# Keys and queries stored by residue, scans one per slot, divisions some slots later, the square of the decay on POOL

### Which function is being tuned?

```python
proj = x @ w_in[l] + b_in[l]
q, k, v, g_attn, u_lru, g_lru, gate_logits = jnp.split(proj, SPLIT_POINTS, axis=-1)
q, k = rope(q), rope(k)                       # 3 groups of 8 heads, 64 wide
for g, (window, dilation) in enumerate(((128, 1), (512, 4), (2048, 16))):
    # query t sees keys t - j*dilation, j = 0..128: positions regrouped by residue mod dilation,
    # bands of 128 queries against [previous block, current block]
    o_g, lse_g = dilated_band_attention(q[:, :, g], k[:, :, g], v[:, :, g], window, dilation)
attn = sum over g of softmax(lse)_g * o_g
y_a = (attn * silu(g_attn)) @ w_attn_proj
u = causal_depthwise_conv(u_lru, conv_w, conv_b)
log_a = -8 * sigmoid(gate_r(u)) * softplus(-lam)
a = exp(log_a)
h_t = a * h_(t-1) + sqrt(1 - exp(2 * log_a)) * (sigmoid(gate_i(u)) * u)      # scan
y_b = (h * silu(g_lru)) @ w_lru_proj
out = (sigmoid(gA) * y_a + sigmoid(gB) * y_b) @ w_out + b_out
x = layer_norm(alpha * x + out)
```

### Which lines change?

Keys and queries at dilations 4 and 16 are written grouped by residue by the rope sum, which reads its two inputs in that order; the scores then read contiguous columns. The square of the decay, exp(2 log a), is the product A*A on POOL and no longer a second exponential. Roots come a slot or so later, and of two scans one runs in the next slot. The last step of the divisions comes 0 to 2 slots later, the spread of the reciprocals one slot earlier for three of the four pairs. The eight loads of the recurrent projection's weights are issued in the last slots of the first stage. The two expressions with `len(WORDER) - 6` (33 here) give the buffers and waits of before.

```diff
--- before.py
+++ after.py
@@ -116,8 +116,8 @@
     _a = UNIT_AT[2] + 2 + 72 * (_t // 2) // 10 + 2 * (_t % 2)
     R_U[_a], R_C[_a + 2], R_G[_a + 4], R_X[_a + 5] = _t, _t, _t, _t
     if _t % 2:
-        _q = next((n for n in (_a + 6, _a + 7) if n + 1 not in POINT), _a + 6)
-        R_Q[_q], R_S[_a + 8] = _t, _t
+        _q = next((n for n in (_a + 7, _a + 8) if n + 1 not in POINT), _a + 7)
+        R_Q[_q], R_S[_a + 9] = _t, _t
 assert max(R_U) < UNIT_AT[9]
 for _t in range(32, 64):
     if _t % 2:
@@ -129,9 +129,9 @@
         _at = next(n for n, uk in POINT.items() if uk == (3 * _p + 2, 2 * _q + 3))
         _f = 4 * _p + _q
         if _p < 3:
-            FIN_G[_at + 1], FIN_R[_at + 4], FIN_W[_at + 5], FIN_B[_at + 8], FIN_M[_at + 11] = _f, _f, _f, _f, _f
+            FIN_G[_at + 1], FIN_R[_at + 4], FIN_W[_at + 5], FIN_B[_at + 7], FIN_M[_at + (13, 11, 12, 12)[_q]] = _f, _f, _f, _f, _f
         else:
-            FIN_G[_at], FIN_R[_at + 2], FIN_W[_at + 2], FIN_B[_at + 3], FIN_M[_at + 5] = _f, _f, _f, _f, _f
+            FIN_G[_at], FIN_R[_at + 2], FIN_W[_at + 2], FIN_B[_at + 3], FIN_M[NS + (10, 12, 13, 14)[_q]] = _f, _f, _f, _f, _f
 for _d in (FIN_G, FIN_R, FIN_W, FIN_B, FIN_M):
     assert len(_d) == 16
 
@@ -271,7 +271,7 @@
         t2 = [t12[:, 1536 + 512 * i:1536 + 512 * i + 512] for i in range(NT2)]
         tab = [tabs[:, 1024 * i:1024 * i + 1024] for i in range(NTAB)]
         wa = [bf(wA[:, 512 * i:512 * i + 512]) for i in range(NWA)]
-        wb = [wa[i] for i in (3, 4, 5, 0, 1, 2)] + [bf(tabs[:, 512 * i:512 * i + 512]) for i in range(4)]
+        wb = [wa[(len(WORDER) - 6 + i) % 6] for i in range(6)] + [bf(tabs[:, 512 * i:512 * i + 512]) for i in range(4)]
         wu = [AGv[:, 3, 1024 * i:1024 * i + 1024] for i in range(2)]
         UO = 8
 
@@ -621,8 +621,8 @@
                 d, ((s0, m0, p0, c0), (s1, m1, p1, c1)) = blocks(u, c)
                 step = 8 * u + c
                 off = 2048 // d
-                kcol = lambda hh, s, m: by_residue(KT[u % 2], d, s, off + m, off + m + 128)[64 * hh:64 * hh + 64]
-                qcol = lambda hh, s, m, cnt: by_residue(QT[u % 2], d, s, m, m + cnt)[64 * hh:64 * hh + 64]
+                kcol = lambda hh, s, m: KT[u % 2][64 * hh:64 * hh + 64, 4096 // d * s + off + m:][:, 0:128]
+                qcol = lambda hh, s, m, cnt: QT[u % 2][64 * hh:64 * hh + 64, 2048 // d * s + m:][:, 0:cnt]
                 if step:
                     pe.wait_ge(s_ex, step)
                 if c == 0:
@@ -901,8 +901,6 @@
                 A, M = RA[a_slot(t)], RM[a_slot(t)]
                 act.wait_ge(s_thr, t + 1)
                 act.activation(out=A, in_=M, func=AF.Exp, bias=col2(D_HSC + ch), scale=col2(D_HSC + ch)).then_inc(s_A, 1)
-                act.wait_ge(s_A, t + 1)
-                act.activation(out=M, in_=M, func=AF.Exp, bias=col2(D_SC1 + ch), scale=col2(D_SC1 + ch)).then_inc(s_M, 1)
 
             def roots(t):
                 act.wait_ge(s_M, t + 1)
@@ -952,6 +950,8 @@
                     read_conv(t - 1)
                 if i < 32:
                     read_u(t)
+                if 3 <= i < 34 and i % 2:
+                    roots(t - 2)
                 point(n)
                 if m is not None:
                     dc = m % 8
@@ -975,8 +975,6 @@
                 if 1 <= i < 33:
                     gate_curves(t - 1)
                     decays(t - 1)
-                    if i % 2 == 0:
-                        roots(t - 1)
                 o = i - 1 - LM - 8
                 if 0 <= o < 30 and o % 2:
                     normed(o // 2)
@@ -1013,8 +1011,15 @@
                 dve.wait_ge(s_t2, i + 1)
                 if u >= 2:
                     dve.wait_ge(s_S, 8 * (u - 1))
-                dst = QT[u % 2][:, c0:c0 + cols] if kind == "q" else KT[u % 2][:, c0 + (2048 if half == "m" else 0):][:, 0:cols]
-                dve.tensor_tensor(out=dst, in0=t1[i % NT1][:, 0:cols], in1=t2[i % NT2][:, 0:cols], op=ALU.add).then_inc(s_rope, 1)
+                d = dil(u)
+                dst, at = (QT[u % 2], c0) if kind == "q" else (KT[u % 2], c0 + (2048 if half == "m" else 0))
+                a, b = t1[i % NT1][:, 0:cols], t2[i % NT2][:, 0:cols]
+                if d == 1:
+                    dst = dst[:, at:at + cols]
+                else:
+                    dst = dst.rearrange("p (r m) -> p r m", r=d)[:, :, at // d:(at + cols) // d]
+                    a, b = (v.rearrange("p (m r) -> p r m", r=d) for v in (a, b))
+                dve.tensor_tensor(out=dst, in0=a, in1=b, op=ALU.add).then_inc(s_rope, 1)
 
             def accumulate(u, c):
                 step = 8 * u + c
@@ -1204,7 +1209,8 @@
                     taps(R_C[n - 1] // 4 + 1)
                 if n in R_S:
                     scan(R_S[n] - 1)
-                    scan(R_S[n])
+                if n - 1 in R_S:
+                    scan(R_S[n - 1])
                 if n in FIN_R:
                     invert(FIN_R[n])
                 if n in FIN_M:
@@ -1270,7 +1277,7 @@
                 if e >= NWB:
                     pool.wait_ge(*b_done(e - NWB))
                 elif e < 6:
-                    pool.wait_ge(*w_done(33 + e))
+                    pool.wait_ge(*w_done(len(WORDER) - 6 + e))
                 else:
                     pool.wait_ge(s_t2, N_ROPE)
                     pool.wait_ge(s_t1, N_ROPE)
@@ -1315,12 +1322,22 @@
                 pool.affine_select(out=p[:, :, 1, :], in_=p[:, :, 1, :], pattern=[[0, 4], [1, 128]], base=0, channel_multiplier=-1,
                                    compare_op=ALU.is_ge, fill=0.0).then_inc(s_mk, 1)
 
+            def load_wlp(kc):
+                pool.dma_start(out=WLP(kc), in_=wlp_d[kc]).then_inc(d_wlp, 16)
+
+            def square(t):
+                A, M = RA[a_slot(t)], RM[a_slot(t)]
+                pool.wait_ge(s_A, t + 1)
+                pool.tensor_tensor(out=M, in0=A, in1=A, op=ALU.mult).then_inc(s_M, 1)
+
             nextw, nextu = NWA, 1
             for n in range(NS):
                 if n - 2 in ROPE_OF:
                     times_sin(n - 2)
                 if n in POINT and POINT[n][1] < 8:
                     keep(*POINT[n])
+                if n - 1 in R_X:
+                    square(R_X[n - 1])
                 while nextw < len(WORDER) and WLAST[WORDER[nextw - NWA]] <= n - 2:
                     load_wa(nextw)
                     nextw += 1
@@ -1330,12 +1347,19 @@
                 if n == UNIT_AT[11] + 3:
                     for e in range(3):
                         load_wb(e)
+                if n == UNIT_AT[11] + 6:
+                    pool.wait_ge(s_pj, UNIT_AT[11] + 5)
+                    pool.wait_ge(s_up, 32)
+                if 0 <= n - UNIT_AT[11] - 6 < 8:
+                    load_wlp(n - UNIT_AT[11] - 6)
             for n in range(NS, NS + 2):
                 if n - 2 in ROPE_OF:
                     times_sin(n - 2)
             nextb = 3
             for i in range(32 + LM + 11):
                 n, m = NS + i, m_of(i - 1)
+                if 2 <= i < 34:
+                    square(30 + i)
                 if m is not None:
                     if m == 0:
                         pool.wait_ge(s_S, 96)
@@ -1350,11 +1374,6 @@
                 while nextb < len(BORDER) and used_in(nextb) <= i + 2:
                     load_wb(nextb)
                     nextb += 1
-                if i == 0:
-                    pool.wait_ge(s_pj, UNIT_AT[11] + 5)
-                    pool.wait_ge(s_up, 32)
-                if i < 8:
-                    pool.dma_start(out=WLP(i), in_=wlp_d[i]).then_inc(d_wlp, 16)
                 if i == 4:
                     pool.wait_ge(s_rope, N_ROPE)
                 if 4 <= i < 8:
```

### What did one profiled run look like?

One profiled execution on the slowest core, in us unless ns is written; L12 is line 12 of the kernel. 1 busy time (PEld: TensorE's weight loads), 2 busy tenths in 40 slices (PEclk: granted clock), 3 DMA queues, 4 the chain that ended last, 5 costly groups with the idle time before them and its releaser, 6 DMA issues.

```text
span 1154.4 us, 24825 instructions; the slowest of 8 cores (1142.0 to 1154.4 us)
## 1 busy us (share of the span) xinstructions
PE 1034.6 (90%) x7432; PEld 525.4 (46%) x7432; DVE 733.8 (64%) x1227; ACT 679.2 (59%) x891; POOL 531.0 (46%) x617
## 2 busy tenths in 40 slices
PE   4789999898997888999998998759999999999993
PEld 1465454545554453545455653214444444444441
DVE  1454467677556857667857567647677766677555
ACT  2216567687766757777625349846676766673221
POOL 5336445355242533435647554403334454455754
PEclk9899999899989998999998999979999999999998
DMA  9997342343313353233454427976966667646622
GB/s 153 202 203 172 80 113 80 86 124 105 85 60 82 92 101 113 84 79 105 111 131 150 101 49 116 155 128 105 212 113 104 111 113 128 119 94 164 163 74 91
DMA packets 89025, 134.14 MB, mean 116 GB/s; under 512 B 15040, under 2 KB 40896, under 8 KB 88896
## 3 DMA queue, kind: packets, MB, share of 16 engines
q0 software_dynamic: 36880, 60.11, 33.7%
q1 hardware_dynamic: 52016, 72.45, 20.1%
HBM read 168.76 MB, written 8.45 MB: 154 GB/s over the span
## 4 chain that ended last, share of the span: by engine, by line
PE 67%; DMA 12%; DVE 9%; issue 5%; ACT 4%; POOL 1%; DVEq 1%; SPq 0%; POOLq 0%; ACTq 0%
PE p L617 21%; PE p L755 14%; PE p L745 8%; PE p L822 5%; DMA s_ACC<-rd 5%; PE pSS L783 4%; DVE s_RR L1097 3%; PE p L701 3%; PE p L813 3%; DMA s_knks<-s_knks 3%; DMA s_XT<-xT 2%; PE p L665 2%; DMA rd<-s_rc 2%; PE pSS L631 2%; DVE s_RR L1091 2%
## 5 line engine op out<-in xcount | busy, mean ns | idle before, releaser
L755 PE MATMUL p<-s_XT,s_wA 128*128 128x512 bf16 (+1 forms) x1088 | 258.8, 387 | 30.9 <-DMA s_XT<-xT 21.1
L1305 POOL TENSOR_TENSOR s_t<-s_knks,s_tabs 128x512 f32<-128x512 bf16 x120 | 150.9, 1264 | 103.4 <-DMA s_knks<-s_knks 91.8
L1313 POOL TENSOR_SCALAR_AFFINE_SELECT s_PP<-s_PP 128x512 bf16<-128x512 bf16 x96 | 71.0, 740 | 274.4 <-ACT s_PP L850 274.1
L755 PEld LDWEIGHTS p<-s_XT,s_wA 128*128 128x128 bf16 x1088 | 100.4, 100 | 168.6 <-issue 71.0
L1006 DVE SCALAR_TENSOR_TENSOR s_t<-p,s_cst,s_tabs 128x512 f32<-128x512 f32 x120 | 86.7, 733 | 118.5 <-ACT s_knks L934 114.1
L934 ACT ACTIVATE s_knks<-p,s_cst 128x512 bf16<-128x512 f32 x120 | 80.4, 674 | 134.7 <-PE p L755 117.9
L617 PE MATMUL p<-s_XT,s_wA 128*128 128x512 bf16 x624 | 145.6, 387 | 13.9 <-DVE s_knks L1109 8.9
L745 PE MATMUL p<-s_wA,s_XT 128*128 128x128 bf16 x1952 | 132.2, 229 | 8.6 <-DVE s_t L1006 7.4
L745 PEld LDWEIGHTS p<-s_wA,s_XT 128*128 128x128 bf16 x1952 | 123.6, 126 | 27.5 <-issue 25.3
L1017 DVE TENSOR_TENSOR s_KQV<-s_t 128x512 bf16<-128x512 f32 x120 | 104.2, 868 | 43.9 <-POOL s_t L1305 43.2
L850 ACT ACTIVATE s_PP<-pSS 128x1024 bf16<-128x1024 f32 x96 | 99.6, 1037 | 33.7 <-PE pSS L645 33.1
(11 more groups left out here) (126 smaller groups left out, 1742.5 us busy)
## 6 DMA issues: line engine op xcount, KB each, us to landing
s_tabs<-tab SPq DMA_DIRECT2D x126, 256.0 KB, 3.6
s_wA<-win POOLq DMA_DIRECT2D x117, 256.0 KB, 6.2
s_knks<-s_knks SPq DMA_DIRECT2D x232, 64.0 KB, 2.2
s_tabs<-win POOLq DMA_DIRECT2D x50, 256.0 KB, 6.8
s_XT<-xT POOLq DMA_DIRECT2D x7, 1024.0 KB, 53.6
s_ACC<-xres SPq DMA_DIRECT2D x9, 512.0 KB, 7.8
y<-s_ACC SPq DMA_DIRECT2D x9, 512.0 KB, 2.7
s_ACC<-rd SPq DMA_DIRECT2D x16, 256.0 KB
```

Source lines behind the costliest of these rows:

```text
L755: ins = pe.matmul(dst[:, 0:cols], lhsT=w[:, 128 * kc:128 * kc + 128], rhs=xcols(kc, lo, cols), start=(kc == 0), stop=(kc == 7))
L1305: pool.tensor_tensor(out=t2[i % NT2][:, 0:cols], in0=ks[i % NKN][:, 0:cols], in1=tab[e % NTAB][:, 512:512 + cols], op=ALU.mult).then_inc(s ...
```

### What were the times without the change?

| What | before |
|---|---|
| time, median of 3 | 1157.85 us |
| time of the profiled execution | 1155.91 us |
| its span (slowest core) | 1154.4 us |
| busy: PE, DVE, ACT, POOL | 1034.6, 733.8, 679.2, 531.0 us |
| PE busy in 40 to 700 us | 607.76 of 660 us |
| PE busy in 700 to 780 us | 54.84 of 80 us |
| PE busy in 780 to 1154 us | 353.71 of 374 us |
| DVE idle for the returned reciprocals (L1045) | 45.0 us, 8 times |
| L1027 (accumulate) at dilation 16, at dilation 1 | 1.04 to 1.09, 0.68 us |

### What did the forecast say?

The prediction took TensorE to bound the kernel nearly everywhere (1034.6 us busy of 1154.4). From 1157.85 us it took 20 for scores, 12 and 3 for stalls, and added 5 for rope sums: about 1128 us, range 1108 to 1152.

### What happened to the run time?

The kernel now needs 2.0% more time.

The change makes the kernel slower. The median of 8 runs is 1180.11 us (1175.34 to 1181.83), against 1157.21 us for the kernel before in the same comparison; the ratio is 1.0199 with a 95% interval of 1.018 to 1.0218, which is 23 us.

A forecast was written before the change was run, and what follows sets the result against it.

The forecast's parts named there:

- 5 for the rope sums: VectorE's rope sums now read at a stride: about 25 us more work at dilations 16 and 4, mostly hidden, charged 5 us.
- ScalarE loses 52 us, POOL gains 82 us; both have room.: Square of the decay: ScalarE drops 64 exponentials of 0.82 us, POOL gains 64 products of about 1.28 us; no time charged.
- 20 of the 28 us of TensorE work reach the end: Attention scores, read contiguously: 21 us saved at dilation 16 and 7 at dilation 4, of which perhaps 20 shorten the kernel.
- 12 of the 25 us back, and 3 from the earlier stalls: TensorE idles 25 us around 700 to 780 us; earlier weight loads and later divisions recover 12, plus 3 from earlier stalls.
- The rival of the forecast: Late POOL product delays scans; ScalarE waits 2 us in 16 pairs, strided sums cost 15: about 1173 us; slower given 0.10.
- "less" for dilation 4: Strided rope sums on VectorE: 0.4 us extra on each of 48 at dilation 16, a smaller extra on 36 at dilation 4.

### Why was the prediction wrong?

The prediction was about 1128 us, 30 us faster than before; the kernel became 23 us slower, 1180.11 us. The forecast described nearly this outcome as the way to the other side, and gave "slower" a chance of a tenth. In steps, each measured by the ratio of two kernels, it had 15 us gained by the storage (20 less 5 for the rope sums; measured 8), 15 gained by the divisions (measured a loss of 3.5), and nothing for the late roots and scans (measured 13.5 lost) or for the product on POOL (14 lost).

**The main cause** is the schedule of the recurrent tiles, in two parts of about equal size. In the first stage the roots and the first scan of each pair now stand a slot later and the second scan two slots later, while only two buffers exist there: ScalarE waited 70.4 us, 24 times and all in the first stage, for a scan before a gate curve (8.1 us, 2 times, before). With the first stage's roots and scans put back, the kernel took 1168.82 us, ratio 1.0091 instead of 1.0199: 12.5 us. And the square as a product on POOL: with it put back on ScalarE the kernel took 1168.13 us, ratio 1.0076: 14 us. With both put back, in both stages, it took 1155.53 us, ratio 0.9959. Each of these ratios is good to some 5 us; by the mean span of all eight cores, which is good to 2, the late slots cost 13 us and the product 11.

**The step that failed: "ScalarE loses 52 us, POOL gains 82 us; both have room."** The sizes were right (ScalarE 679.2 to 626.7 us, POOL 531.0 to 616.2), the conclusion was not. Busy shares of 59% and 46% say nothing of when a result is needed. ScalarE, VectorE and POOL each execute in order, and the product made a hand-over ScalarE to POOL to ScalarE out of what was one engine's own sequence: with the product on POOL in the earlier slots ScalarE waited 31.5 us before the roots, in place of 1.7 us. The later slots removed most of this wait (9.3 us stayed) and made the one for the scan, and ScalarE's lateness went on to TensorE, whose wait for exponentials before a step of scores rose from 11.4 to 23.5 us. The 52 us taken from ScalarE bought nothing, since it spent them waiting.

**A price that was left out: VectorE beside POOL.** The forecast charged VectorE only for strided sums. But its busy time rose by 94 us, of which the strided sums are 30; of the rest some 10 came with the storage, 18 with the late slots and 36 with the product (733.8 us before, 775.2 with the storage alone, 773.1 with the divisions, 791.6 with the late slots, 827.6 with the product). The diagonals of the convolution went from 338 to 456 ns and the gate product from 728 to 980, about half of it without the product on POOL (396 and 851 ns with the late slots and the square still on ScalarE). The scan's input went from 735 to 939 ns, and this was not the product's doing, as it took 991 ns with the late slots alone; with the earlier slots the product slows it too, from 723 to 818. Instructions with one operand in PSUM kept their time (746 to 747 ns). With an idle product on POOL, which nobody reads, the diagonals took 469 ns, against 396 without it, and the mean span rose by 7 us of the product's 11. The Trainium skill, page "SBUF — State Buffer", section "Who interferes with whom", has VectorE contend with GpSimd where an instruction has two SBUF inputs or runs in a two-port mode, and not where it has one SBUF input outside of such modes; the trace agrees, 728 to 980 ns for the first kind and 746 to 747 for the last.

**"20 of the 28 us of TensorE work reach the end" was mis-sized.** The work saved was right (29.7 us measured, 0.33 us a step instead of 1.08), but with the storage alone the kernel won 8 us (ratio 0.9929), as the rope sums took 31.3 us more of VectorE. The forecast charged 5 us for them, though their own duration was nearly foreseen (25 us estimated). On top of the late slots and the product the two ratios can't tell what the storage is worth (1.0193 without it, 1.0199 with it); the mean spans have 5 us gained by it there too.

**"12 of the 25 us back, and 3 from the earlier stalls" held at its place and was given back elsewhere.** The changed kernel won 10.7 us in the three slots of the second stage where the last divisions wait (26.9 us behind the kernel before at their start, 16.2 at their end), and the 45.0 us of idle time before the last step of the divisions fell to 0.1. But with storage and divisions alone the kernel was no faster than with the storage alone (0.9959 against 0.9929), and 4 us slower by the mean span: 35.8 us of new idle time stood before the reciprocal, where VectorE had waited 2.0, now for the gather.

**The rival of the forecast** had ScalarE wait 2 us in each of 16 pairs and gave 1173 us. The mechanism was there, and the waits were twice as long, 4.4 us a pair and 70.4 us in all. In steps, the rival gained 5 us by the storage (measured 8), lost 32 by the waits (measured 27.5 for the late slots and the product together) and gained 12 by the divisions (measured a loss of 3.5). So its 1173 us came near for the main reason that the runs show, though it had no price for the product by itself. It should have had the larger chance: the change put the scan of a pair into the very slots where the next pair's gate curves start, and this could be read from the diff (the next pair begins 7.2 slots on, its gates 4 slots later, so 11.2; the scans moved from 10 to 11 and 12).

### What carries over to other kernels?

Before moving work to a less busy engine, follow the hand-overs in the engines' order: who waits for the result, in which slot, and which buffer that frees. Count from the last reader of a buffer to its next writer and leave at least one slot: with two buffers reused every 7 slots, the last reader stood at slot 10 and the next writer at slot 11, and moving the reader by one or two used up the margin. Work moved to POOL is also paid by VectorE's two-operand work beside it, so price it with a row where both run at once. Moving VectorE's own work to other slots can slow it too (the gate product took 763 ns in the earlier slots and 851 in the late ones, with no product on POOL in either). Count idle time by what ended it, since a removed wait (45 us before the divisions' last step) can reappear one instruction earlier.

### What did the runs show of the hardware?

- The rope sum with both float32 inputs read at a stride took 1.08 to 1.09 us at dilation 4 (a step of 16 bytes) and 1.14 to 1.21 us at dilation 16 (64 bytes), against 0.69 us in order (medians over all 8 cores of the changed kernel and of the one with the storage alone). The forecast's "less" for dilation 4 was wrong: the price is nearly the same for both.
- The scores read bfloat16, both operands of the matmul. A step took 0.33 us in order, 0.56 us at dilation 4 (8 bytes; 232.17 to 232.73 us in the trace before) and 1.08 us at dilation 16 (32 bytes; eight matmuls, which took 0.33 us in order too). The Trainium skill, page "SBUF — State Buffer", section "Door 1: The DMA port swizzle (why `[64,N]` ≈ `[32,N]`)", ties the price to each access that crosses to a new 16-byte line, and has a step of up to 4 float32 or 8 bfloat16 elements as free. The trace agrees that the longer steps, at dilation 16, cost time. It differs for the shorter ones: a step of 4 float32 elements took 1.08 us against 0.69 and a step of 4 bfloat16 elements, with two hits per line, 0.56 us against 0.33, and the measurement decides.
- A POOL mask of 128x512 with a median of 0.63 us took 1.16 us beside VectorE's product of two SBUF tiles (the scan's input) and 1.54 us beside the scan, so the slowing goes both ways.
